# Key and value products of a memory head between the mixture's output products

### What is the reference?

```python
# first block, after the token mixers' gates and branches:
h = h + merged @ w_mix_out                       # merged: 512 x 1024
n = rms_norm(h, norm_mem)                        # 512 x 1024
mem_n = rms_norm(mem, norm_mem_kv)               # 256 x 1024
q = (n @ w_mem_q).reshape(B, S, 4, 256)          # four memory heads
k, v = jnp.split(mem_n @ w_mem_kv, 2, axis=-1)   # each reshaped to (B, 256, 4, 256)
s = jnp.einsum('bshd,bmhd->bhsm', q, k) * (256 ** -0.5)
p = jax.nn.softmax(s, axis=-1)
o = jnp.einsum('bhsm,bmhd->bshd', p, v).reshape(B, S, 1024)
h = h + o @ w_mem_o
...
```

### What does the change do?

The products of `mix_out` and steps 0 to 3 of `mem0` are issued in a new order: `mix_out` 0 to 3, `mem0` 0, `mix_out` 4, `mem0` 1, `mix_out` 5, `mem0` 2, `mix_out` 6 and 7, `mem0` 3. `place_of` gives each its place in the stream, and with it its bank, and the weight stream is put in that order on the host. ScalarE empties the first three key and value banks between the squares of the mixture's output. The matmul that sums the squares over the features (`norm_sum("mem")`) moves from behind `mem0` 1 to behind `mem0` 4, the first query product.

```diff
--- before.py
+++ after.py
@@ -111,6 +111,17 @@
 def q_turn(c):
 
     return FIRST["q_turn"] + c if c < 2 else FIRST["q_turn2"] + c - 2
+
+
+WOVEN = {("mix_out", 4): 5, ("mix_out", 5): 7, ("mix_out", 6): 9, ("mix_out", 7): 10,
+         ("mem0", 0): 4, ("mem0", 1): 6, ("mem0", 2): 8, ("mem0", 3): 11}
+
+
+def place_of(stage, c):
+
+    if (stage, c) in WOVEN:
+        return FIRST["mix_out"] + WOVEN[stage, c]
+    return FIRST[stage] + c
 
 
 def g_r(c):
@@ -586,7 +597,7 @@
 
 
                 for c in range(c0, c0 + n):
-                    out = open_bank(FIRST[stage] + c)[:, :width]
+                    out = open_bank(place_of(stage, c))[:, :width]
                     for k, x in enumerate(xs):
                         if k % BLK == 0:
                             r = open_slot()
@@ -601,8 +612,8 @@
             def turn_chunk(stage, raw, at, k, tiles=ST):
 
 
-                out_of_bank(pe, FIRST[stage] + raw)
-                out = open_bank(FIRST[stage] + at)
+                out_of_bank(pe, place_of(stage, raw))
+                out = open_bank(place_of(stage, at))
                 for t in range(tiles):
                     cs = slice(P * t, P * t + P)
                     last = nc.tensor.transpose(out[:, cs], vraw[:, k % 2, cs], ident[:, :])
@@ -910,7 +921,7 @@
             def project_part(stage, c, xs, a, b):
 
 
-                g = FIRST[stage] + c
+                g = place_of(stage, c)
                 if a == 0:
                     open_bank(g)
                     open_slot()
@@ -984,10 +995,14 @@
             for k in range(16):
                 mix_step("att_mix", k, att)
             norm_sum("memory", MEM)
-            project("mix_out", 0, DC, parts(mgH, mgL, DC), inputs="merged")
-
-
             mn_parts = parts(mnH, mnL, DC)
+            mg_parts = parts(mgH, mgL, DC)
+            project("mix_out", 0, 4, mg_parts, inputs="merged")
+            pe.wait_ge(nl_made, SPLIT["memory"] + DC)
+            for j in range(4):
+                project("mem0", j, 1, mn_parts, MEM)
+                if j < 3:
+                    project("mix_out", 4 + j, 1 + j // 2, mg_parts)
 
             def mem_step(h, j):
                 stage, k0 = f"mem{h}", TURNED[f"mem{h}"]
@@ -999,10 +1014,9 @@
                 else:
                     project(stage, j, 1, n_parts, inputs="mem" if h == 0 and j == 4 else None)
 
-            pe.wait_ge(nl_made, SPLIT["memory"] + DC)
-            for j in range(8):
+            for j in range(4, 8):
                 mem_step(0, j)
-                if j == 1:
+                if j == 4:
                     norm_sum("mem")
 
             def mem_beside(x):
@@ -1419,7 +1433,7 @@
                     high(name, c, dst[:, c, :])
 
             def residual(stage):
-                return lambda c: out_of_bank(act, FIRST[stage] + c)
+                return lambda c: out_of_bank(act, place_of(stage, c))
 
             act.dma_start(vec[:, :], vecs).then_inc(ld_vec, 16)
 
@@ -1474,11 +1488,6 @@
                 high("memory", c, mnH[:, c, :], MEM)
                 if c in (3, 5):
                     squares("mem", hT, residual("mix_out"), chunks=[c // 2 - 1])
-            for c in range(DC):
-                if c >= 2:
-                    squares("mem", hT, residual("mix_out"), chunks=[c])
-                high("mem", c, nH[:, c, :])
-
             def mem_out(h, j):
                 stage, k0, c = f"mem{h}", TURNED[f"mem{h}"], 2 * h + j % 2
                 if j < 2:
@@ -1489,9 +1498,16 @@
                     c = 2 * h + (j - 5) // 2
                     turned_out(stage, j, k0 + (j - 5) // 2, mv[:, :, P * c:P * c + P], MEM)
 
-            mem_out(0, 0)
+            for c in range(DC):
+                if 4 <= c < 7:
+                    mem_out(0, c - 4)
+                if c >= 2:
+                    squares("mem", hT, residual("mix_out"), chunks=[c])
+                high("mem", c, nH[:, c, :])
+            mem_out(0, 3)
+
             deviation("mem")
-            for j in (1, 2, 3, 5, 7):
+            for j in (5, 7):
                 mem_out(0, j)
 
             def mem_beside(x):
@@ -2100,7 +2116,7 @@
 
                 def use(c):
                     out = open_split(name, c)
-                    out_of_bank(dve, FIRST[stage] + c)
+                    out_of_bank(dve, place_of(stage, c))
                     V.tensor_scalar(out, hT[:, c, :], vcol(gain, c), None, ALU.mult).then_inc(nt_made, 1)
                     if c:
                         low(name, c - 1, nH, nL)
@@ -2454,6 +2470,11 @@
     for h in range(MEM_HEADS):
         cs = slice(256 * h, 256 * h + 256)
         parts[f"mem{h}"] = np.concatenate([blocks(w[:, cs]) for w in (mem_k, mem_v, a["w_mem_q"][0])], 0)
+    both = np.concatenate([parts["mix_out"], parts["mem0"]], 0)
+    order = sorted([("mix_out", c) for c in range(DC)] + [("mem0", c) for c in range(6)],
+                   key=lambda s: place_of(*s) if s[1] < 4 or s[0] == "mix_out" else FIRST["mem0"] + s[1])
+    both = both[[c if stage == "mix_out" else DC + c for stage, c in order]]
+    parts["mix_out"], parts["mem0"] = both[:DC], both[DC:]
     out = [parts[name] for name, need in STREAM if sum(need)]
     n = sum(len(x) for x in out)
     return np.concatenate(out + [np.zeros((SLOTS - n, P, SLOT), np.float32)], 0)
```

### Where does the old version spend its time?

The page is one execution under the profiler, slowest core; times in us unless marked ns, Lnnn a source line. Parts: engine busy times, 40 slices in busy tenths (PEclk is TensorE's granted clock), DMA queues, the critical chain, the costliest instruction groups (busy, mean ns, idle before and its releaser), DMA issues.

```text
span 1522.0 us, 19925 instructions
## 1 busy us (share of the span) xinstructions
PE 1451.7 (95%) x6948; PEld 1138.0 (75%) x6948; DVE 1035.3 (68%) x1879; ACT 455.3 (30%) x886; POOL 838.7 (55%) x675
## 2 busy tenths in 40 slices
PE   4999999999998899999999999999899999999998
PEld 3777777776777788687888888887677777667886
DVE  6557798687259531588999995335977897686255
ACT  4555441466123111321010101102243334364111
POOL 3534323443565777266777776766645443444663
PEclk9999999999999999999999999999999999999999
DMA  5221111211332333132333333333333531322331
GB/s 204 70 70 42 42 42 49 63 56 56 114 94 84 111 110 103 51 97 84 97 97 97 97 97 99 109 102 128 85 123 98 104 87 47 118 75 99 109 96 57
DMA packets 37018, 135.61 MB, mean 89 GB/s; under 512 B 4296, under 2 KB 4552, under 8 KB 36296
## 3 DMA queue, kind: packets, MB, share of 16 engines
q1 hardware_dynamic: 33264, 121.13, 26.1%
q10 hardware_dynamic: 3672, 13.35, 3.4%
HBM read 127.64 MB, written 6.82 MB: 88 GB/s over the span
## 4 chain that ended last, share of the span: by engine, by line
PE 76%; DVE 14%; issue 4%; ACT 3%; POOL 1%; PEld 1%; DMA 0%; PEldq 0%; ACTq 0%; DVEq 0%; POOLq 0%
PE pair L575 21%; PE pair L577 20%; PE pair L576 20%; PE pair L845 3%; PE pair L873 3%; DVE X L1828 2%; PE pair L857 2%; DVE nL L1666 1%; PE pair L775 1%; DVE rstd L1684 1%; DVE sums L1675 1%; DVE nt L1688 1%; POOL wL L530 1%; DVE lev L1837 1%; DVE hT L2206 1%
## 5 line engine op out<-in xcount | busy, mean ns | idle before, releaser
L530 POOL TENSOR_TENSOR wL<-ring,wH 128x1024 fp32r<-128x1024 f32 x223 | 551.8, 2474 | 18.6
L575 PE MATMUL pair<-nH,wH 128*128 128x512 f32 x1064 | 427.8, 402 | 16.8 <-DVE nL L1666 9.1
L577 PE MATMUL pair<-nH,wL 128*128 128x512 f32 x1064 | 415.8, 391 | 0.0
L576 PE MATMUL pair<-nL,wH 128*128 128x512 f32 x1064 | 415.8, 391 | 0.0
L527 POOL TENSOR_TENSOR tick<-tick 128x1 f32<-128x1 f32 x223 | 56.3, 252 | 645.0 <-PE pair L577 635.6
L575 PEld LDWEIGHTS pair<-nH,wH 128*128 128x128 f32 x1064 | 200.3, 188 | 82.7 <-issue 27.5
L528 POOL TENSOR_SCALAR wH<-ring 128x1024 fp32r<-128x1024 f32 x223 | 239.3, 1073 | 0.0
L577 PEld LDWEIGHTS pair<-nH,wL 128*128 128x128 f32 x1064 | 200.5, 188 | 43.1
L576 PEld LDWEIGHTS pair<-nL,wH 128*128 128x128 f32 x1064 | 200.8, 189 | 40.6 <-issue 1.6
L1513 ACT ACTIVATE sgb<-cv 128x512 f32<-128x512 f32 x22 | 13.9, 634 | 208.9 <-DVE cv L2148 208.9
L575 PE MATMUL pair<-aH,wH 128*128 128x512 f32 x176 | 69.1, 392 | 0.0
(11 more groups left out here) (386 smaller groups left out, 2677.3 us busy)
## 6 DMA issues: line engine op xcount, KB each, us to landing
ring<-stream SPq DMA_DIRECT2D x223, 512.0 KB, 3.6
gvec<-gv ACTq DMA_DIRECT2D x1, 2560.0 KB
hT<-xT SPq DMA_DIRECT2D x4, 512.0 KB, 5.7
x_d<-hT ACTq DMA_DIRECT2D x1, 2048.0 KB, 7.3
toep<-gvec ACTq DMA_DIRECT2D x8, 256.0 KB, 3.5
hT<-x_d ACTq DMA_DIRECT2D x1, 2048.0 KB, 9.6
out<-yo SPq DMA_DIRECT2D x4, 512.0 KB, 4.2
cD<-const_d ACTq DMA_DIRECT2D x1, 1345.0 KB, 5.9
```

Source lines behind the costliest of these rows:

```text
L530: pool.tensor_tensor(wL[:, r % SPL, :], ring[:, r, :], wH[:, r % SPL, :].bitcast(F32), ALU.subtract).then_inc(split_done, 1)
L575: mm(out, a[0], b[0], start=first, stop=False)
L576: mm(out, a[0], b[1], start=False, stop=False)
L577: return mm(out, a[1], b[0], start=False, stop=last)
```

### What were the times without the change?

| | |
|---|---|
| median of 3 runs | 1524.61 us (1521.25 to 1524.68) |
| profiled execution, its own time | 1524.03 us |
| span of the profile | 1522.0 us |
| TensorE busy with matmuls | 1451.7 us, 95% |
| VectorE busy | 1035.3 us, 68% |
| GpSimd busy | 838.7 us, 55% |
| ScalarE busy | 455.3 us, 30% |
| chain that ended last, TensorE's share | 76% |
| granted TensorE clock, mean | 0.997 of full |

### What happened to the run time?

Slower: a run takes 0.55% more time than it did.

The changed kernel takes 1531.6 us (median of 7 runs, 1528.07 to 1533.66) against 1524.25 us (7 runs, 1519.76 to 1524.68) before: 0.55% slower, ratio 1.0055 with a 95% interval of 1.0043 to 1.0066, or 8.4 us (6.6 to 10.1); the medians are 7.4 us apart. The profiled execution took 1533.22 us, its span is 1531.2 us.

A forecast was written before the change was run, and what follows sets the result against it. TensorE was taken to bound the kernel. A gain of about 1.2 us against a 1.7 us loss, the exposed chain and up to 0.7 us for a low part summed to 5.5 us slower: 1530.0 us, range 1526.0 to 1534.0.

The forecast's parts named there:

- No gain from alternating: Mixture and short products: each short product still costs a split's length, about 3.8 us against 4.15, gaining about 1.2 us.
- The bank of `mix_out` 3: First pair: mixture product 4 needs this bank, freed at 484.7 instead of ready near 483, losing about 1.7 us.
- The chain: Sum, root, reciprocal, scaled query: about 5.9 us from near 524.2; second query product starts near 530.3 instead of 525.0.
- a wait for a low part: Last low part of the split weights: may add up to 0.7 us.
- The step that failed: Second query product: start near 530.3 us instead of 525.0; no slower matmuls behind the wait were counted.
- The sum of 5.5 us: Whole change: all terms together make the kernel 5.5 us slower.
- What came back: Behind the second query product: no slack seen, as the memory attention follows at once.

### Why was the prediction right in sign and short in size?

**The main cause.** The loss comes from the move of the sum matmul behind the first query product. In the changed kernel TensorE waits 4.65 us for the bank of that product, because the bank is freed only by the scaled query, and that query waits for the chain of sum, root and reciprocal. With this move alone, in the old order of the products, the kernel took 1530.44 us against 1521.34 us before on the same chip, and its trace has the same wait of 4.65 us and loses 6.5 us in the same stretch. With the alternation kept but the first query product freed from the chain (its factor left out), 1.56 of the 8.85 us that the changed stretch lost remained. The alternation has a share in the wait as well: it put off the last sums of squares, the sum matmul's input, to 523.39 (508.40 before). The matmul ran 3.65 us after that, at 527.04, so an earlier place inside the first query product might have saved most of the wait; this was not tried.

**No gain from alternating.** The prediction said that the wait for split weights would not go away, since with two buffers a split starts at the end of the long product and outlasts the short one. That held: three waits of 1.09 to 1.13 us stand in the changed kernel, and two pairs of a short and a long product took 9.70 and 9.74 us. Less the 5.45 us of a long one, a short product costs about 4.25 us. The prediction had 3.8 us and a gain of 1.2 us against 4.15 us each before (four times that difference would be 1.4 us); that term was mis-sized, and nothing was gained. The split itself took 3.70 us as forecast, but it started 0.31 us behind the short product's first matmul (492.24 against 491.93), and the next product started 0.15 us behind its end.

**The bank of `mix_out` 3.** The fifth `mix_out` product had to wait for it: forecast as a loss of about 1.7 us, in the trace 1.69 us. But this does not come on top of a split, as the sum had it: the split for the same product was over at 484.54, the bank came free at 486.30, and the first short product cost 4.78 us, not 3.8 + 1.7. The first query product starts 0.84 us later than before, where 0 to 0.5 us was forecast; that this is so near is in part luck, as the two errors pull opposite ways.

**The chain.** Forecast: the second query product starts near 530.3 us. Measured: 532.93 us, less the 1.63 us by which this execution was late ahead of the change, 531.30. Before it was 525.01. The chain itself lasted 5.89 us from the sum matmul to the next product (527.04 to 532.93), where 5.9 us was forecast; its first term, 1.1 us for the sum matmul, for which no row was shown, measured 1.06 us (527.04 to 528.10). It began later than the forecast 524.2, at 525.41, as the first query product started later and took 0.58 us longer, 0.33 us of it a wait for a low part (up to 0.7 us was forecast for that). The Trainium skill, under "Perfetto Trace Analysis", section "Optimizing Tensor Performance", asks for groups of matmuls to rotate through PSUM banks so that emptying one overlaps the next; this trace agrees as far as it goes, as the 4.65 us are an emptying that did not overlap: with two alternating banks the next product needed the one that was not empty yet. A third bank was not tried.

**The step that failed.** The sum of 5.5 us put the second query product, behind the wait, at its old length. It took 8.15 us instead of 5.60, as the granted clock stood at 0.50 behind the wait, until about 538. This is 2.55 of the 8.85 us, and most of the difference between forecast and trace (3.35 us). With 36 unused matmuls in the wait the clock stayed at 1.00 and the product took 5.58 us. The forecast had the wait, but put the slower matmuls behind it at nothing. The Trainium skill says under "TensorE: Matmul & The Clock Gate", Part 1, that the array runs at half its clock by default and that sustained work releases it; the trace agrees, with 0.42 us from matmul to matmul behind the wait (533.96 to 534.38) and 0.23 us later in the same product (538.80 to 539.03).

**What came back.** Nothing, as forecast: without the 1.63 us the two traces are 8.85 us apart at the first score of the memory attention and 9.1 us at the last output tile.

The predicted time was 1530.0 us with a range of 1526.0 to 1534.0; measured were 1531.6 us. The likeliest outcome named, slower by over 0.3%, is what happened.

### What carries over to other kernels?

With two buffers for split weights, alternating short and long products didn't hide a split that is longer than the short product (3.7 against 2.9 us): look at what releases the split, not at the average load. When independent work is woven into a stage, the stage ends later, so follow what hangs on its end: here a chain of 5.9 us, hidden before behind the work that was moved, came to hold a bank that the next product needed. Price an idle time of TensorE together with the clock of the matmuls behind it.

### What was not expected of the hardware?

A single idle wait of 4.65 us cost another 1.6 us (the sum matmul moved alone, 7.18 us for the product) to 2.6 us (the changed kernel, 8.15 us) in the product behind it, by a granted clock of 0.50. The two waits were equally long to 0.01 us, so the length of the wait alone doesn't set this cost; what else does was not tried. Two other rows bear this out. Behind a wait of 4.37 us ahead of another sum matmul (1102.54) the kernel before was granted 0.50 as well (1104 to 1106). Behind a wait of 2.03 us near 214 us the changed kernel was granted 0.50 (215 to 217) and the kernel before 1.00, in the same unchanged code. With the wait filled by matmuls the granted clock stayed at 1.00 and the product took 5.58 us.
